# Hybrid decoder layer: the band of the d=1 attention units added to the scores by TensorE, and the norm's squares on VectorE

### What is the reference?

```python
dist = ATTN_BLOCK + qi - kj                 # qi: 128 queries, kj: 256 keys
band = (dist >= 0) & (dist <= span)         # span = window // dilation = 128
scores = jnp.where(mask, scores, -jnp.inf)  # scores = q.k / 8
...
p = jnp.exp(scores - m[..., None])
l = jnp.sum(p, axis=-1)
o = jnp.einsum('bhrnqk,bhrnke->bhrnqe', p, vw)
...
oh = oh * lax.rsqrt(jnp.mean(oh * oh, axis=-1, keepdims=True) + NORM_EPS)
```

### What does the change do?

For `d1` and `p1` units TensorE first writes the band into the score tile with one matmul per head, an identity as weights and a bf16 tile of 0 and -65536 as data; the score matmuls then accumulate onto it. The exponential makes the -65536 entries 0. The VectorE product is gone, and the values wait for the exponential itself. The squares, 32 of 128x1024, move from ScalarE to VectorE, right after the eviction that makes their input, two steps earlier in the list than they stood on ScalarE. The mask tile shrinks from 1024 to 512 bf16 a partition, and the identity tile moves to the memory kept through all stages.

```diff
-        msk1 = sb("msk1", [128, 2, 4, 128], BF16)
+        neg1 = sb("neg1", [128, 2, 256], BF16)
...
             if units[g][1] in ("d1", "p1"):
-                n_d += 1
-                msk_of[g] = (s_mskD, n_d)
+                msk_of[g] = (s_exp, g + 1)
...
-        ADD_LAG, SQ_LAG, SUM_LAG, Y_LAG = LAG, LAG + 2, LAG + 4, LAG + 6
+        ADD_LAG, SUM_LAG, Y_LAG = LAG, LAG + 4, LAG + 6
...
                 t = psc[rg % 2]
-                for ks, qs, col, w in score_blocks(g):
+                blocks = score_blocks(g)
+                band = units[g][1] in ("d1", "p1")
+                if band:
+                    if g == first_band:
+                        e.wait_ge(s_neg1, 2)
+                    m = neg1[:].rearrange("p k q -> p (k q)")
+                    m = m[:, 128:256] if units[g][1] == "p1" else m[:, 0:blocks[-1][2] + blocks[-1][3]]
+                    for hh in range(2):
+                        e.matmul(out=t[:, hh, 0:m.shape[1]], lhsT=identb[:], rhs=m, start=True, stop=True)
+                for ks, qs, col, w in blocks:
...
-                        ins = e.matmul(out=like(t[:, hh, col:col + w], qs[1]), lhsT=kTb[s % 2][hp, ks], rhs=query_ap(qTb[s % 2], hh * 64, *qs), start=True, stop=True)
+                        ins = e.matmul(out=like(t[:, hh, col:col + w], qs[1]), lhsT=kTb[s % 2][hp, ks], rhs=query_ap(qTb[s % 2], hh * 64, *qs), start=not band, stop=True, skip_group_check=band)
...
         def act_b(e):
...
-                for n in pair_sums_at(step, SQ_LAG):
-                    squares(n)
...
         def dve_b(e):
...
-            def mask(g):
-                e.wait_ge(s_exp, g + 1)
...
-                e.tensor_tensor(out=t, in0=t, in1=m, op=ALU.mult).then_inc(s_mskD, 1)
...
+            def squares(n):
+                s, st = divmod(n, 4)
+                e.wait_ge(s_ev, s * 8 + 4 + st + 1)
+                if n:
+                    e.wait_ge(s_pU, n)
+                else:
+                    stage_wait(e, 1, "dve")
+                e.tensor_tensor(out=SQA[:], in0=accF[n % 2][:], in1=accF[n % 2][:], op=ALU.mult).then_inc(s_SQA, 1)
...
                 if g in closes:
                     evict(g)
-                if step < NU and units[step][1] in ("d1", "p1"):
-                    mask(step)
+                    if units[g][1] == "d1":
+                        squares(units[g][0] * 4 + units[g][2] % 4)
```

More of the change, by code:

```diff
@@ L32, in _split_2pi @@
     return float(c1), float(c2), float(c3)
+NEG = 65536.0
 C_G = 0
@@ L118, in build @@
         onesb = sb("onesb", [128, 128], BF16)
+        identb = sb("identb", [128, 128], BF16)
         eps_ap = CST[:, C_EPS:C_EPS + 1]
@@ L131, in build @@
         RST = sb("RST", [128, 512], F32)
-        identb = sb("identb", [128, 128], BF16)
         trib = sb("trib", [128, 128], BF16)
@@ L315, in build @@
         s_exp = sem("exp")
-        s_mskD = sem("mskD")
         s_mskP = sem("mskP")
         s_AM = sem("AM")
-        s_msk1 = sem("msk1")
+        s_neg1 = sem("neg1")
         s_pv = sem("pv")
@@ L1245, in build @@
         opens, closes, pv_after, last_use, msk_of = set(), set(), {}, {}, {}
-        n_pv = n_d = n_p = 0
+        n_pv = n_p = 0
         seen = {}
@@ L1263, in build @@
         closes = set(seen.values())
+        first_band = min(g for g in range(NU) if units[g][1] == "d1")
         prob_prev, seen = {}, {}
@@ L1513, in unit @@
                 e.activation(out=cols_of(prob(g)[:], g), in_=cols_of(psc[ring_of_unit[g] % 2][:], g), func=AF.Exp, scale=0.125).then_inc(s_exp, 1)
[L1515 to L1522, removed]
             def rsqrt(n):
@@ L1544, in dve_b @@
             e.wait_ge(s_AM, 16)
[L1545 to L1549, removed]
-            def mask(g):
-                e.wait_ge(s_exp, g + 1)
[L1553 to L1559, removed]
-                e.tensor_tensor(out=t, in0=t, in1=m, op=ALU.mult).then_inc(s_mskD, 1)
+            for k in range(2):
+                e.tensor_scalar(out=neg1[:, k, :], in0=AM[:], scalar1=1.0, scalar2=NEG, op0=ALU.subtract, op1=ALU.mult).then_inc(s_neg1, 1)
             def evict(g):
@@ L1583, in scale @@
                     e.wait_ge(s_yT, n)
-                else:
-                    stage_wait(e, 1, "dve")
                 for hh in range(2):
```

### What did one profiled run look like?

One profiled execution on the slowest core, in us unless ns is written; L12 is line 12 of the kernel. 1 busy time (PEld: TensorE's weight loads), 2 busy tenths in 40 slices (PEclk: granted clock), 3 DMA queues, 4 the chain that ended last, 5 costly groups with the idle time before them and its releaser, 6 DMA issues.

```text
span 968.3 us, 20336 instructions; the slowest of 8 cores (959.8 to 968.3 us)
## 1 busy us (share of the span) xinstructions
PE 851.2 (88%) x5792; PEld 458.1 (47%) x5792; DVE 597.6 (62%) x888; ACT 608.4 (63%) x966; POOL 425.4 (44%) x474
## 2 busy tenths in 40 slices
PE   1599989989999999999999788877798888799996
PEld 1144445445445444454454344544465665554443
DVE  4256465475475466465651631888877786787776
ACT  3155556457457456565574555988899899854444
POOL 5114344635445346247154264656666776600000
PEclk9799999999999999999999997988989999999999
DMA  8994511513414215115112445587786853579995
GB/s 169 177 206 129 153 55 67 163 34 89 130 42 140 71 53 172 39 67 153 45 66 78 101 140 125 115 174 161 176 196 157 223 151 90 174 241 297 315 318 243
DMA packets 126874, 137.85 MB, mean 142 GB/s; under 512 B 67120, under 2 KB 108848, under 8 KB 126256
## 3 DMA queue, kind: packets, MB, share of 16 engines
q1 hardware_dynamic: 106528, 107.85, 38.4%
q0 software_dynamic: 10112, 12.58, 8.4%
q10 hardware_dynamic: 10128, 16.12, 5.8%
HBM read 104.55 MB, written 42.47 MB: 152 GB/s over the span
## 4 chain that ended last, share of the span: by engine, by line
PE 64%; DVE 11%; ACT 10%; issue 9%; DMA 4%; ACTq 1%; DVEq 0%; SPq 0%; POOL 0%; POOLq 0%
PE pp L471 29%; PE pO L1483 7%; PE pc L1430 6%; PE pc L1432 6%; PE pp L469 5%; PE psc L1452 4%; ACT P L1513 4%; DVE CUM L893 3%; ACT Pa L1513 1%; PE ptr L481 1%; DMA W_F<-w_in 1%; DVE accF L1577 1%; DVE Y1b L1588 1%; DMA Y<-pos 1%; DVE Mt L901 1%
## 5 line engine op out<-in xcount | busy, mean ns | idle before, releaser
L1513 ACT ACTIVATE P<-psc 128x1024 bf16<-128x1024 f32 (+2 forms) x128 | 114.7, 955 | 17.7 <-PE psc L1452 17.1
L1048 POOL TENSOR_TENSOR qdec<-QS,E 128x512 bf16<-128x512 f32 x32 | 43.0, 1342 | 155.2 <-ACT E L715 120.5
L1452 PE MATMUL psc<-qTb,kTb 64*128 64x128 bf16 (+1 forms) x936 | 82.4, 290 | 26.3 <-ACT P L1513 15.8
L1040 POOL TENSOR_SCALAR stB<-stS,gt 128x128 bf16<-128x128 f32 x96 | 56.5, 605 | 77.9 <-DVE stS L947 77.7
L1483 PE MATMUL pO<-P,V 128*128 128x128 bf16 (+1 forms) x752 | 77.8, 251 | 10.9 <-ACT LNRb L1528 4.5
L885 DVE CAST Vt<-pp 128x512 bf16<-128x512 f32 x32 | 21.3, 686 | 103.1 <-PE pp L469 103.0
L1634 POOL TENSOR_SCALAR_AFFINE_SELECT P<-P 128x512 bf16<-128x512 bf16 x64 | 54.6, 858 | 62.2 <-ACT P L1513 62.2
L1056 POOL TENSOR_TENSOR yh<-Y,SG 128x512 bf16<-128x512 f32 x32 | 50.2, 1600 | 62.2 <-ACT SG L647 62.2
L471 PE MATMUL pp<-hnT,W_F 128*128 128x512 bf16 x256 | 61.0, 399 | 14.9 <-ACT TH L635 11.2
L471 PE MATMUL pp<-hnT,W_aq 128*128 128x512 bf16 x256 | 66.5, 413 | 4.6 <-DVE Vt L885 4.6
L1452 PEld LDWEIGHTS psc<-qTb,kTb 64*128 64x128 bf16 x936 | 43.4, 125 | 56.7 <-issue 51.2
(11 more groups left out here) (152 smaller groups left out, 1907.3 us busy)
## 6 DMA issues: line engine op xcount, KB each, us to landing
zt<-x SPq DMA_DIRECT2D x32, 512.0 KB, 11.2
out<-zt SPq DMA_DIRECT2D x32, 512.0 KB, 11.8
xt<-x ACTq DMA_DIRECT2D x24, 512.0 KB, 5.5
V<-v_scr SPq DMA_DIRECT2D x14, 768.0 KB, 9.2
v_scr<-vst SPq DMA_DIRECT2D x32, 192.0 KB, 1.8
qk_scr<-qst SPq DMA_DIRECT2D x32, 128.0 KB, 1.9
qk_scr<-kst SPq DMA_DIRECT2D x32, 128.0 KB, 1.9
yh_scr<-yh SPq DMA_DIRECT2D x32, 128.0 KB, 4.8
```

The source lines that it names most:

```text
L1040: e.tensor_scalar(out=stB[i % 2][:, c, :], in0=src, scalar1=gt[:, h, c:c + 1], scalar2=None, op0=ALU.mult).then_inc(s_stB, 1)
L1452: ins = e.matmul(out=like(t[:, hh, col:col + w], qs[1]), lhsT=kTb[s % 2][hp, ks], rhs=query_ap(qTb[s % 2], hh * 64, *qs), start=True, stop ...
L1513: e.activation(out=cols_of(prob(g)[:], g), in_=cols_of(psc[ring_of_unit[g] % 2][:], g), func=AF.Exp, scale=0.125).then_inc(s_exp, 1)
```

### How long did it take before?

| | |
|---|---|
| time, median of 3 runs | 977.79 us (973.41 to 991.56) |
| the profiled execution's span, slowest core | 968.3 us (cores 959.8 to 968.3) |
| TensorE (PE) busy | 851.2 us, 88% |
| VectorE (DVE) busy | 597.6 us, 62% |
| ScalarE (ACT) busy | 608.4 us, 63% |
| GpSimd (POOL) busy | 425.4 us, 44% |
| chain that ended last | PE 64%, DVE 11%, ACT 10%, issue 9%, DMA 4% |

### What did the forecast say?

In attention ScalarE and TensorE were both near their limit, and TensorE alone would be the limit after the change. The terms +30 - 18 - 9 - 2 gave about +1 us; the forecast was 977 us, 80% range 960 to 995.

### Faster or slower?

Run time went up by 0.52%.

| | before | after |
|---|---|---|
| time, median of 20 runs | 973.29 us | 978.66 us |
| profiled execution, cores | 959.8 to 968.3 us | 962.4 to 976.0 us |
| attention, first to last score matmul, mean of 8 cores | 250.1 us | 254.3 us |
| PE busy (share of the span) | 851.2 us (88%) | 868.0 us (89%) |
| DVE busy | 597.6 us (62%) | 603.0 us (62%) |

The kernel became slightly slower: the ratio of after to before is 1.0052, 95% interval 1.0038 to 1.0066, so the loss is small but clear of the noise. The 977.79 us known at first was a median of three runs; twenty runs put the kernel before at 973.29 us. The slowest core happens to be core 6 in both profiles, but it entered attention 4.4 us later in the one after, in code that the change doesn't touch.

What follows compares the result with a forecast made beforehand.

Steps and rivals of the forecast that it cites:

- the shrinking waits: Attention: TensorE's waits for a backlogged ScalarE go, 3 to 4 us per 50 us stretch, 15 to 20 in all.
- the squares that came: Attention, VectorE: 32 squares arrive from ScalarE, estimated at 1.2 us each, 39 us; no term in the sum.
- VectorE 10 us lighter: Attention: VectorE loses 48 us of band products, gains 39 us of squares, so ends about 10 us lighter.
- VectorE's band products are mostly off the path: Attention: these 48 us themselves waited 19 us for exponentials; shorter waits on VectorE gain only 2 us.
- The band matmuls, 30 us of work of which little stays: Attention, TensorE: two matmuls in each of 68 units, as much as 126 full ones at 0.236 us, add 30 us.
- a better clock: Attention: TensorE, standing still less, keeps its full clock longer, 7 to 10 us in all, 9 in the sum.
- The strongest case on the other side: Attention: band matmuls fill no idle time, clock stays 0.90, giving 1005 us; slower by over 2% had chance 0.12.

### Why was the prediction wrong?

The forecast was 977.0 us against the 977.79 us known then, a gain of under 1 us; measured was a loss of 0.52%, 5 us. The added matmuls and the shrinking waits were foreseen; what failed is the step that gave both VectorE operations next to no price on the path: 2 us for the band product that went, and nothing for the squares that came. The runs showed 11.2 us for the first and 8.4 us for the second. The forecast's own sum was also not kept to: its terms come to +1 us, which on 977.79 is 979 and a small loss, while the number given was 977. That 977.0 lies within 2 us of the measured 978.66 is luck: the time known for the kernel before was 4.5 us too high, and the errors of the two prices, 9 us and 8 us, nearly cancel. The times of the combinations, in us:

| band of the d=1 units | squares on ScalarE | squares on VectorE |
|---|---|---|
| product on VectorE | 973.2 (before) | 994.3 |
| added by TensorE | 970.2 | 978.7 (after) |
| none | 962.0 | 972.0 |

**The main cause of the loss: the squares on VectorE.** The prediction put 39 us of squares against 48 us of products taken away, called VectorE 10 us lighter and left it there; measured, VectorE's busy time rose from 597.6 to 603.0 us. With the squares put back on ScalarE and the band on TensorE the kernel took 970.2 us; with them on VectorE 978.7 us; the attention stage took 247.3 and 254.3 us, mean of 8 cores. The 8.4 us don't come from the work that VectorE got: when 24 of the 32 squaring products took one input from PSUM instead of SBUF, with everything else in place, the kernel took 969.9 us (the product is then not the square and the norm's factors differ, but the amount of work is the same). They come from VectorE and GpSimd stopping each other: VectorE's product of two SBUF inputs, and GpSimd's select, the operation that masks the d=4 and d=16 units. The timeline of core 1 after, 719 to 726 us (start, length, engine, operation), shows it:

```profile
719.65 0.63 POOL L1618 TENSOR_SCALAR_AFFINE_SELECT Pa<-Pa 128x512 bf16<-128x512 bf16 x1
...
720.24 0.63 POOL L1617 TENSOR_SCALAR_AFFINE_SELECT Pa<-Pa 128x512 bf16<-128x512 bf16 x1
...
720.50 1.45 DVE L1571 TENSOR_TENSOR SQA<-accF 128x1024 bf16<-128x1024 f32 x1 [0.17 <-DVE accF L1562]
720.83 1.61 POOL L1618 TENSOR_SCALAR_AFFINE_SELECT Pa<-Pa 128x512 bf16<-128x512 bf16 x1
...
722.41 0.63 POOL L1617 TENSOR_SCALAR_AFFINE_SELECT Pa<-Pa 128x512 bf16<-128x512 bf16 x1
...
723.01 2.20 DVE L1580 SCALAR_TENSOR_TENSOR Y1b<-accF,CST,Rrb 64x512 f32<-64x512 f32 x2
...
723.59 1.08 POOL L1617 TENSOR_SCALAR_AFFINE_SELECT Pa<-Pa 128x512 bf16<-128x512 bf16 x1
...
724.62 1.08 POOL L1618 TENSOR_SCALAR_AFFINE_SELECT Pa<-Pa 128x512 bf16<-128x512 bf16 x1
...
725.30 0.63 ACT L1533 ACTIVATE Rrb<-LNRb 128x512 f32<-128x512 f32 x1 [1.18 <-DVE Y1b L1580]
...
725.86 0.38 PE L1493 MATMUL pO<-Pa,V 128*128 128x128 bf16 x2 [0.17 <-POOL Pa L1618]
```

A select takes 0.63 us; the one that meets the square takes 1.61 us, and its end lies 0.5 us behind the square's. The scaling products, also with two SBUF inputs, make it 1.08 us. The Trainium skill, "SBUF — State Buffer", section "Who interferes with whom", states that a VectorE instruction with two SBUF inputs contends with a GpSimd instruction that reads SBUF, since its second input comes through the shared read interface, and that one with at most one SBUF input outside VectorE's 2-port performance modes does not; the traces agree, with 1037 ns for the mean of the select group that most often meets the squares, against 692 ns with one input from PSUM and 786 ns with the squares on ScalarE. In the timeline of core 1 of that run, each of the 26 selects of 128x512 that are listed singly and overlapped with no VectorE instruction but a product with one input from PSUM took 0.63 to 0.64 us, as long as those with nothing beside them; in the changed kernel the 11 that overlapped with a square alone took 1.40 us on average.

GpSimd is busy 185 us of the stage's 255, so its share of the span told nothing. One way by which its longer selects reach the kernel's time is seen in the second half of attention, where they stand between exponential and values. The chain of core 1 from 700 to 850 us, after:

```profile
by line: PE pO L1493 23.7%; issue 15.0%; PE psc L1462 12.5%; POOL Pa L1618 11.4%; PE psc L1458 9.4%; ACT P L1523 8.2%; POOL Pa L1617 7.8%; ACT Pa L1523 5.8%; DVE accF L1562 1.6%; ACT LNRb L1529 1.6%; DVE Y1b L1580 1.4%; PE pO L1505 1.1%; AC
```

and with the squares back on ScalarE:

```profile
by line: PE pO L1493 36.1%; PE psc L1462 20.0%; PE psc L1458 10.1%; issue 8.4%; ACT P L1523 7.2%; ACT Pa L1523 5.5%; ACT LNRb L1538 2.5%; DVE accF L1573 2.5%; PE pO L1505 1.8%; POOL Pa L1620 1.6%; ACT SQA L1532 1.1%; POOL Pa L1619 1.1%; PE 
```

The selects named there hold 19.2% of the 150 us in the first and 2.7% in the second. In the waits of core 1's stage TensorE stood still for GpSimd 7.3 us, against 1.1 with the squares on ScalarE; and ScalarE, whose exponentials stand behind its own norm factors, waited 11.2 us for VectorE's scaling to free the factor tile:

```profile
ACT Rrb L1533 <- DVE Y1b L1580: 11.2, 11, 1.8
...
PE pO L1493 <- POOL P L1628: 6.6, 2, 3.3
...
PE pO L1493 <- POOL Pa L1618: 0.7, 4, 0.2
```

With the squares on ScalarE this wait for the scaling does not appear, and with one SBUF input it is 1.7 us. These two ways are not the whole account, though. With the squares on ScalarE and the same product done on VectorE for nobody, the kernel took 980.1 us, yet TensorE waited only 0.2 us for GpSimd, ScalarE 0.2 us for the scaling, and the chain of that run from 700 to 850 us names no select. That the collisions cost the 8.4 us is shown; by which waits they do is open. Of the 7.5 us by which core 1's stage is longer with the squares on VectorE, 3.6 are idle time of TensorE and 3.9 busy time, at a clock of 0.96 instead of 0.98.

**"VectorE's band products are mostly off the path", priced at 2 us.** Too small by a factor of over five. With the squares on ScalarE and no band at all the kernel took 962.0 us, 11.2 less than the kernel before. The wait row read for it said only that the products waited for exponentials, not who waited for the products, or for what they held up. TensorE's direct wait for the products was indeed small; in the kernel before, on core 1 (total us, times, longest us):

```profile
PE pO L1483 <- DVE P L1560: 2.4, 6, 0.5
```

The rest went by other ways. When the product goes, core 1's stage is 7.5 us shorter, 3.7 of it idle time of TensorE and 3.8 busy time, with the clock at 0.96 instead of 0.93, and GpSimd's work falls from 162.1 to 151.7 us. The product too has both inputs in SBUF, and it does collide: in the kernel before, the 21 singly listed selects of 128x512 on core 1 that overlapped with nothing on VectorE but a band product took 0.82 us on average, up to 1.09, against 0.63. That the collisions make up the 11.2 us is argued, not shown: no run gave the product one SBUF input.

**The band matmuls, 30 us of work of which little stays.** The direction was right, the terms were off. They occupy TensorE 41.8 us in core 1's stage (136 matmuls; the 112 of 512 columns took 36.8 us, 0.33 us each, against 0.236 us taken from the projections). TensorE's other matmuls took 17.9 us less than before, where 9 had been put down to a better clock, which rose from 0.93 to 0.96 on average; how much of the 17.9 us is the clock was not tested. Its idle time fell by 18.2 us, as forecast. Together that is the 5.7 us by which the stage of core 1 grew. That sum doesn't say what each part of the change costs; the runs by parts do. With the squares on ScalarE, TensorE's busy time rose by only 23.8 us when the matmuls came, its clock from 0.96 to 0.98, and 18.1 us of its idle time went; the matmuls cost 8.3 us. The reason given was wrong: the waits were to go because ScalarE gets lighter, but they went with the squares still on ScalarE. Nor did ScalarE's 34 us buy anything: squares on ScalarE 970.2 us, on VectorE nearly free of collisions 969.9 us.

**The strongest case on the other side**, band matmuls wholly on the path at a clock of 0.90 and 1005 us, did not come: the clock from 700 to 750 us, 0.90 before on core 6, rose to 1.00.

In sum, -11.2 us for the product, +8.3 for the band on TensorE and +8.4 for the squares make +5.5 us (978.66 - 973.19). They are steps along one path through the table, so they add up by construction, and each price depends on what else is there: moving the squares costs 21.1 us with the product in place and 10.0 us with no band, the band matmuls 6.7 us with the squares on VectorE. The first two steps alone are the gain of 3 us that the change could have had.

### What carries over to other kernels?

Before an elementwise operation is moved to VectorE, count its inputs from SBUF and look at what GpSimd does at that moment: one product of 1.2 us with two of them cost GpSimd about 1 us here (32 of them 30.6 us), so the four groups of selects took 23% longer. Take one input from PSUM where it still lies there, or leave the operation on ScalarE, even if ScalarE looks like the busier engine. And price an operation that "only waits" by leaving it out in a run, not by its own waits or those of its readers: the band product was worth 11 us, and TensorE waited for it 2.4 us.

### What did the runs show of the hardware?

- A GpSimd select of 128x512 bf16 takes 0.63 us undisturbed, 1.08 us beside VectorE's 64x512 products of two SBUF inputs, 1.61 us beside one of 128x1024 fp32. The other side is slowed too: the square takes 1.22 us at its shortest with both inputs from SBUF, 1.22 to 1.23 us every time with one input from PSUM, and 1.37 us on average with both from SBUF.
- Useless work can raise the time as much as needed work: a product that nobody reads added 9.9 us, while 24 us more of TensorE time added 8.3 us.
- The mean granted clock of TensorE in core 1's attention was 0.93 before and 0.96 after; with the squares on ScalarE it was 0.96 without the band matmuls and 0.98 with them; with product and squares both on VectorE, where TensorE stood still 58 of 267 us, it was 0.91.
- A 512-column band matmul between 64-row score matmuls took 0.33 us on average on core 1, more than the 0.236 us in the projections. The clock is not all of it: from 700 to 847 us, at a clock of 1.00, 66 of them took 19.8 us, 0.30 us each.
